# A hybrid attention, RWKV and expert-retrieval trunk: another order and timetable of the mixing work between the gathers, and two more gathers ahead of GpSimd's own operations

## The chip, the cores and the metric

The kernel runs on one core of a Trainium2 chip, in one launch. The metric is device time in microseconds from start to end of the program, as a median of runs. Engines are TensorE (PE), VectorE (DVE), ScalarE (ACT), GpSimd (POOL) and SyncE (SP); each works through its own queue of instructions in order, and semaphores tie the queues together.

## The reference

Two layers act on 256 tokens of width 1024. Each layer:

```
h = rmsnorm(x);  f = h @ w_in + b_in            # 2592 columns
attn = rmsnorm(swa_sink_attention(f[:768]))      # 8 query heads, 2 key heads, chunks of 64, window of 2 chunks
rw   = rwkv7_mix(f[768:])                        # token shift, low-rank gates, delta-rule state, group norm, bonus
x = x + concat(attn, rw) @ w_out
x = x + peer(rmsnorm(x))                         # 8 heads: top 16 of 128 + 128 keys, top 16 of 256 pairs
gate = sigmoid(rmsnorm(x) @ ple_gate)
x = x + (p @ ple_proj) * gate
```

`peer` picks, for every token and head, 16 of 16384 experts; each has a row of 1024 numbers `u` and a row of 1024 numbers `v`. It adds `gelu(u . h) * gate * v` over the 128 experts of a token. So each token fetches 128 rows of 8 KB per layer. A last RMSNorm ends the kernel.

## The kernel before

**Units and slots.** The 256 tokens are two blocks of 128, one token to a partition. With two layers that makes four units, u = 0 to 3 (`UNITS`, `BLOCKS`): unit u is block u % 2 of layer u // 2. Each unit has 128 slots (`SLOTS`), one for each expert of a token. A slot is one indirect gather of 128 rows of 8 KB (1 MB) by GpSimd (L497) into one of `NB` = 7 buffers `gath`; a dot product with the normalised row on VectorE (L1353, `dot_made`); gelu, weight and a diagonal matrix `diag` on ScalarE (L791, L767, L771, `diag_made`); and the sum over experts on TensorE, two 128x512 products with that diagonal (L2022, recorded as four matmuls), which ends with the semaphore `spent`. The gather of slot n waits until slot n - 7 is spent.

**Mixing between the slots.** The first layer's mixing for all 256 tokens comes first, with nothing beside it (to about 205 us). From then on the slots run through, and all else is put between them. While the slots of unit u + 1 run, the engines do `tail(u)` (the end of unit u: adding the experts' sum, the gate and the per-layer input) and, for u = 0 and 1, `mix(u)`: the whole mixing of the second layer for block u, with the first ranking of that block's experts. So unit 1 carries mix(0) and unit 2 carries mix(1).

**The timetable.** The dict `AT` (L73) gives each operation's slot. On each engine `at(name)` calls that engine's `upto(u + 1, AT[name])`, which issues the engine's part of every slot below that number; then comes the operation. Each engine's order is thus fixed: an operation at slot t stands ahead of the engine's part of slot t. Names on TensorE: `tiles(name)` also puts in the input projection's 21 tiles (L2092, 16 matmul records each), tile p at slot `inp` + p; `a_up`, `w_up`, `g_up` are the low-rank products (L2141, L2147, L2154) that share PSUM bank 6; `sc0`, `sc1` the attention scores (L2114), `pt0`, `pt1` the transposes of the weights (L2127), `pv` the product with the values (L2168), `kss` and `rn` the sums and the spreading of the key norms (L2162, L2174), `bonus` (L2178), `tok0` to `tok2` and `prod0`, `prod1` the turns and products of the chunks, `level` the steps of a triangular inverse (every `period` = 3 slots), `chunk0` and `chunk1` the scan over two chunks of 64, `out0` and `out1` the output projection's rows. ScalarE's `..._out`, `lora_in`, `exps`, `decay` take results from PSUM with or without a function; some functions need another activation table, which is an instruction of its own in the trace (ACT_TABLE_LOAD). VectorE has `lg0`, `lg1` (logits and maxima), `mix_lora` to `mix_v` (the token shift), `csum`, `kmax`, `ao`, `ao_ms`, `kkn`, `arbt`, `ao_n`, the group norms and the ranking (`keys`, `pairs`, `experts`).

**GpSimd.** It issues the gathers and raises small tensors to the power -1/2: `norm` (for `rstd`), the key norms at `kmax` (L516), the attention norm at `ao_ms` (L519) and the group norms' roots, `inverse_roots(b, 0)` at `chunk1` and `inverse_roots(b, 1)` at `chunk1` + 6 (L504). Its `upto` runs ahead of the timetable by gathers (L490). VectorE's `group_norm(cc, 0)` makes the variance, `group_norm(cc, 1)` waits for the root and multiplies (L1542).

**The regular ranking** of the heads within a unit is on VectorE behind slots with n % 16 of 2, 6, 10, 14 (units 0 and 1) or 5, 7, 9, 14 (units 2 and 3). In units 2 and 3 TensorE also makes the queries of the next head behind every slot 16h (L2004, 32 matmul records) and its scores two slots later (L2012).

**Weight slabs.** SyncE streams slabs of 1 MB into a ring of 4 in the order of `STREAM`, which is sorted by slots of `AT`; slab q is loaded when slab q - 4 has been used. Slab 7 of `w_in` (tile 17 on) takes the place of the low-rank slab, which `g_up` uses last.

Of the kernel before, what the change touches and what calls it, by code (L numbers as in the profile page):

```python
# [61 lines left out]
def fills(layer, n):  # L62
# [106 lines left out]
def hybrid_encoder(nc, x, w_slabs, experts, gain_ffn, vecs, consts, p_t, g_final, out):  # L169
    with ExitStack() as ctx:  # L170
# [279 lines left out]
        def _(pool):  # L450
# [81 lines left out]
        def _(act):  # L532
# [297 lines left out]
            def mix(b, at):  # L830
# [37 lines left out]
                act.activation(xwb[0:64], fmB[0:64, T_LORA], ACT.Tanh).then_inc(lora_in, 1)  # L868
                tiles_out("a_out")
                act.wait_ge(lora_ps, 3 + 3 * b + 1)  # L870
                act.activation(xgb[:], fmB[:, T_GATE:T_GATE + 2], ACT.Sigmoid)
                for t in range(4):
                    ins = act.activation(avB[:, t], PS[:, 6, t * P:(t + 1) * P], ACT.Sigmoid, bias=V[:, C_A0 + t:C_A0 + t + 1])
                ins.then_inc(gates_ready, 1)
# [7 lines left out]
                tiles_out("w_out")  # L882
                act.wait_ge(lora_ps, 3 + 3 * b + 2)
                for t in range(4):
                    ins = act.activation(swB[:, t], PS[:, 6, t * P:(t + 1) * P], ACT.Sigmoid, bias=V[:, C_W0 + t:C_W0 + t + 1])
# [90 lines left out]
        def _(dve):  # L976
# [417 lines left out]
            def mix(b, at):  # L1394
# [149 lines left out]
                for cc in range(2):  # L1544
# [912 lines left out]
```

## Time and profile before

| | us |
|---|---|
| median of 3 runs | 1748.3 |
| lowest and highest | 1748.11, 1749.08 |
| the profiled execution, its own time | 1749.08 |
| its span, first to last instruction | 1747.3 |
| PE busy (matmuls) | 1525.5 (87%) |
| DVE busy | 1156.2 (66%) |
| ACT busy | 800.3 (46%) |
| POOL busy | 627.0 (36%) |
| gathers, 512 | 536.90 MB |
| weights and other loads | 102.39 MB |

A slice of the page is a fortieth of the span, 43.7 us. Busy shares are means over stages with different limits; the windows and timelines below look at single stages. Slots start at about 212 us (unit 0), 545 (unit 1), 931 (unit 2) and 1363 us (unit 3), by VectorE's first dot of each; the last slot ends at about 1712 us.

### The profile page before, as it was taken

Reading aid. Unit: us, or ns where it says so; the run is one execution under the profiler, and the core shown is the slowest. Engines: PE = TensorE matmul, PEld = TensorE weight load, DVE = VectorE, ACT = ScalarE, POOL = GpSimd, SP = SyncE. Lnnn points to the kernel's source line nnn. Section 1 sums busy time; section 2 is a strip of 40 time slices with the busy share of each in tenths; the row PEclk is TensorE's granted clock in tenths of the full one; section 3 lists DMA queues with packets and bytes.
Section 4 is the critical chain, followed back from the end, with each engine's and each line's share of the span. In section 5 each row is a group of like instructions: output and inputs, shape, how many; then the busy total and the mean of one; then the engine's idle time right before and its main releaser. Section 6 shows DMA issues by size and latency. Waiting matters only on the chain.

```text
span 1747.3 us, 24266 instructions
## 1 busy us (share of the span) xinstructions
PE 1525.5 (87%) x8788; PEld 857.9 (49%) x8788; DVE 1156.2 (66%) x2834; ACT 800.3 (46%) x2263; POOL 627.0 (36%) x559
## 2 busy tenths in 40 slices
PE   8999688888988898999979998989987988788885
PEld 7988444444433366454434466645542443333422
DVE  5676677777777556878676456567765657666652
ACT  5563444444445447444344435544343444444442
POOL 0010244444454332345344321333444434444440
PEclk9999899999999999999999999999998999999998
DMA  7312499999999999999999997999999999999991
GB/s 304 122 50 75 155 426 427 427 427 421 427 423 427 427 426 381 373 400 393 426 417 427 427 426 297 380 357 361 398 393 393 426 428 426 419 421 427 426 427 55
DMA packets 88820, 640.76 MB, mean 367 GB/s; under 512 B 9856, under 2 KB 9984, under 8 KB 11392
## 3 DMA queue, kind: packets, MB, share of 16 engines
q0 software_dynamic: 73728, 536.90, 74.6%
q1 hardware_dynamic: 14976, 102.39, 14.4%
q8 instruction: 64, 1.05, 0.2%
q14 instruction: 52, 0.43, 0.1%
HBM read 638.20 MB, written 1.05 MB: 366 GB/s over the span
## 4 chain that ended last, share of the span: by engine, by line
PE 47%; DMA 23%; DVE 19%; ACT 7%; issue 2%; POOL 1%; SPq 0%; ACTq 0%; POOLq 0%; DVEq 0%
PE PS L2022 25%; DMA gath<-in_experts,idx 22%; DVE gath L1353 7%; PE PS L1650 4%; PE PS L2092 3%; PE PS L2068 3%; PE PS L2314 2%; ACT diag L771 2%; PE PS L2004 1%; ACT stat L767 1%; PE PS L1666 1%; DMA ring<-in_w_slabs 1%; DVE onehot L1327 1%; DVE picked L1329 1%; DVE chosen L1330 1%
## 5 line engine op out<-in xcount | busy, mean ns | idle before, releaser
L2022 PE MATMUL PS<-gath,diag 128*128 128x512 f32 x2048 | 989.6, 622 | 184.4 <-ACT diag L771 182.9
L497 POOL DMA_INDIRECT gath<-in_experts,idx x512 | 587.3, 1147 | 860.8 <-PE PS L2022 783.6
L1353 DVE CUSTOM_DVE_ANT_0 gath<-gath,xn 128x1024 f32<-128x1024 f32 x512 | 618.1, 1223 | 339.4 <-DMA gath<-in_experts,idx 335.7
L2022 PEld LDWEIGHTS PS<-gath,diag 128*128 128x128 f32 x2048 | 375.4, 195 | 686.6 <-issue 347.5
L791 ACT ACTIVATE stat<-hid 128x1 f32<-128x1 f32 x512 | 103.5, 202 | 606.7 <-DVE hid L1353 600.3
L771 ACT ACTIVATE diag<-cst,stat 128x128 f32<-128x128 f32 x512 | 205.6, 402 | 48.3 <-ACT stat L767 1.5
L767 ACT ACTIVATE stat<-stat,gate 128x1 f32<-128x1 f32 x512 | 150.8, 294 | 18.6
L2092 PEld LDWEIGHTS PS<-hB,ring 128*128 128x128 f32 x672 | 85.2, 200 | 27.3 <-issue 27.1
L1650 PE MATMUL PS<-hTh,high 128*128 128x256 f32 x296 | 89.6, 303 | 2.9 <-DVE hTl L1009 2.4
L2092 PE MATMUL PS<-hB,ring 128*128 128x128 f32 x672 | 85.6, 283 | 6.4 <-DMA ring<-in_w_slabs 6.4
L1650 PE MATMUL PS<-hTh,low 128*128 128x256 f32 x296 | 83.3, 281 | 0.0
L1650 PE MATMUL PS<-hTl,high 128*128 128x256 f32 x296 | 83.2, 281 | 0.0
L988 DVE TENSOR_TENSOR low<-ring,high 128x1024 fp32r<-128x1024 f32 x45 | 54.5, 1221 | 19.4 <-ACT high L545 19.3
L2004 PEld LDWEIGHTS PS<-hQ,ring 128*128 128x128 f32 x512 | 59.7, 192 | 7.7 <-issue 7.7
L2068 PE MATMUL PS<-ring,hB 128*128 128x512 f32 x128 | 60.6, 606 | 1.8 <-ACT hB L818 1.8
L2004 PE MATMUL PS<-hQ,ring 128*128 128x128 f32 x512 | 59.7, 275 | 0.0
L1650 PEld LDWEIGHTS PS<-hTh,high 128*128 128x128 f32 x296 | 55.7, 188 | 7.2 <-DVE low L988 3.6
L1650 PEld LDWEIGHTS PS<-hTl,high 128*128 128x128 f32 x296 | 55.8, 188 | 2.9 <-issue 2.9
L465 POOL TENSOR_SCALAR stat<-stat 128x1 f32<-128x1 f32 x14 | 6.4, 458 | 138.6 <-ACT xn L555 138.6
L1650 PEld LDWEIGHTS PS<-hTh,low 128*128 128x128 f32 x296 | 55.7, 188 | 0.0
L545 ACT CAST high<-ring 128x1024 fp32r<-128x1024 f32 x45 | 46.7, 1045 | 8.0 <-PE PS L1666 6.2
L1353 DVE DVE_READ_ACCUMULATOR2_ANT hid<- 128x1 f32 x512 | 42.3, 83 | 0.0
(415 smaller groups left out, 1485.5 us busy)
## 6 DMA issues: line engine op xcount, KB each, us to landing
ring<-in_w_slabs SPq DMA_DIRECT2D x92, 1024.0 KB
gath<-in_experts,idx POOLq DMA_INDIRECT x512
gffn<-in_gain_ffn SPq DMA_DIRECT2D x3, 512.0 KB, 5.7
xres<-in_x SPq DMA_DIRECT2D x2, 512.0 KB, 4.4
out<-xn SPq DMA_DIRECT2D x2, 512.0 KB, 7.4
cst<-in_consts SPq DMA_DIRECT2D x1, 680.0 KB, 10.7
p_raw<-in_p_t SPq DMA_DIRECT2D x1, 512.0 KB, 15.3
gfin<-in_g_final SPq DMA_DIRECT2D x1, 512.0 KB
```

Of the source, the lines that this page charges most:

```text
L497: pool.indirect_dma_start(gath[:, n % NB], None, experts[n // (TB * SLOTS)], bass.IndirectOffsetOnAxis(ap=idx[:, tb, h, k:k + 1], axis=0)) ...
L545: act.copy(high[:, tile.count % DEEP], raw(tile.slab, tile.half)).then_inc(part_hi, 1)
L767: act.activation(c, c, ACT.Copy, scale=gate[:, u % TB, h, k:k + 1]).then_inc(hid_gated, 1)
L771: act.activation(diag[:, n % ND], ident, ACT.Copy, scale=c).then_inc(diag_made, 1)
L791: act.activation(hgel[:, n % ND:n % ND + 1], hid[:, n % (TB * SLOTS):n % (TB * SLOTS) + 1], ACT.Gelu).then_inc(gel_made, 1)
L988: dve.tensor_tensor(low[:, b], raw(tile.slab, tile.half), high[:, b].bitcast(F32), ALU.subtract).then_inc(low_dve, 1)
L1353: dve.tensor_tensor_reduce(out=half_row, in0=half_row, in1=xn[:, v % TB], scale=1.0, scalar=0.0, op0=ALU.mult, op1=ALU.add, accum_out=hid[ ...
L1650: ins = mm(dst, w[:, b, ks], h[:, k], start=n == 0, stop=n == 3 * KT - 1)
L2004: ins = mm(PS[:, 7, c * P:(c + 1) * P], w[:, c * D + k * P:c * D + (k + 1) * P], hQ[:, k], start=k == 0, stop=k == KT - 1, skip_group_chec ...
L2022: ins = mm(PS[:, 2 * (v % TB) + s], diag[:, n % ND], gath[:, n % NB, D + 512 * s:D + 512 * (s + 1)], start=n % SLOTS == 0, stop=n % SLOTS ...
L2068: ins = mm(PS[:, 2 * tb + n], hB[:, k], w[:, k % 2 * D + n * 512:k % 2 * D + (n + 1) * 512], start=k == 0, stop=k == KT - 1, skip_group_ch ...
L2092: ins = mm(PS[:, 4 + p % 2, 0:P], w[:, m % 2 * D + k * P:m % 2 * D + (k + 1) * P], hB[:, k], start=k == 0, stop=k == KT - 1)
```

## The change

Three things. GpSimd's `upto` issues gathers up to `t + NB` rather than `t + NB - 2` before an operation placed at slot t. The timetable moves: the input tiles begin at slot 25 rather than 23, and from the triangular inverse on everything is 2 to 4 slots earlier. And operations change places within engines: on TensorE `pt0` before `w_up`, `pt1` before `g_up`, `pv` before `kss`, `aoT` before `tok0`; on ScalarE the gate sigmoid of `xgb` at `lora_in` rather than at `a_out`, the sigmoid of `avB` behind the exponentials, that of `swB` behind the copy of `pt0`, the copy of `pt1` before `decay`; on VectorE `ao_ms` and `ao_n` earlier in the order, and the first group norm's second part at `chunk1` rather than at `chunk1` + 2.

```diff
@@ AT
-    summed=2, rows_tr=3, squared=3, rows=5, gate=6, sigmoid=15, proj=15, gated=18,
-    square=18, xn=20, tr=20, hT=22, inp=23, evac=25,
-    mix_lora=34, mix_k=38, mix_r=43, mix_v=46,
-    vt=30, vt_out=32, sc0=32, lg0=34, sc1=34, lg1=36, exps=38, pt0=39, pt0_out=41, pt1=41, pt1_out=43, pv=43, ao=45, ao_sq=45, ao_ms=47,
-    ao_n=49, aoT=49, aoT_out=51,
-    lora_in=35, a_up=35, a_out=37, w_up=37, w_out=39, g_up=39, g_out=41, csum=41, decay=42,
-    kss=41, kmax=43, rn=44, kkn=46, bonus=47, bonus_v=49, arbt=48,
-    tok0=47, tok0_out=49, tok1=49, tok1_out=51, prod0=51, tok2=52, tok2_out=54, mask0=54, prod1=54, mask1=57, xinit=57, xinit_out=59,
-    level=59, period=3, chunk0=76, chunk1=82, yT=90, ym=92, out0=87, out1=93, added=98,
-    square2=98, xn2=100, tr2=100, hT2=102, hn=103, q=102, q_out=105, s=105, s_out=107, keys=108, pairs=109, experts=110, exp0=110, gates=112)
+    summed=2, rows_tr=3, squared=4, rows=5, gate=7, sigmoid=16, proj=17, gated=18,
+    square=20, xn=22, tr=23, hT=24, inp=25, evac=26,
+    mix_lora=36, mix_k=40, mix_r=44, mix_v=48,
+    vt=32, vt_out=33, sc0=33, lg0=35, sc1=35, lg1=37, exps=38, pt0=39, pt0_out=41, pt1=41, pt1_out=43, pv=43, ao=45, ao_sq=46, ao_ms=47,
+    ao_n=49, aoT=49, aoT_out=51,
+    lora_in=37, a_up=37, a_out=39, w_up=39, w_out=41, g_up=41, g_out=42, csum=43, decay=44,
+    kss=42, kmax=44, rn=45, kmod=45, kkn=47, bonus=48, bonus_v=50, arbt=49,
+    tok0=48, tok0_out=50, tok1=50, tok1_out=51, prod0=51, tok2=52, tok2_out=53, mask0=53, prod1=54, mask1=55, xinit=55, xinit_out=57,
+    level=57, period=3, chunk0=73, chunk1=79, yT=87, ym=89, out0=84, out1=89, added=94,
+    square2=95, xn2=97, tr2=97, hT2=99, hn=101, q=100, q_out=102, s=102, s_out=104, keys=105, pairs=106, experts=107, exp0=107, gates=109)
@@ GpSimd, upto
-                while done[0] < min(SLOTS * u + t + NB - 2, SLOTS * (u + 1)) or t == SLOTS and done[0] < SLOTS * (u + 1):
+                while done[0] < min(SLOTS * u + t + NB, SLOTS * (u + 1)):
@@ ScalarE, mix (order of the parts)
-    lora_in: tanh(xwb) | a_out: sigmoid(xgb), sigmoid(avB) | exps | w_out: sigmoid(swB) | pt0_out | g_out | decay | pt1_out | ao_sq
+    lora_in: tanh(xwb), sigmoid(xgb) | exps | a_out: sigmoid(avB) | pt0_out | w_out: sigmoid(swB) | g_out | pt1_out | decay | ao_sq
@@ ScalarE, chunks
-                    at(f"chunk{cc}", 3)
+                    at(f"chunk{cc}", 2)
                     act.wait_ge(sa_ps, 8 + 2 * (2 * b + cc + 1))
...
-                    at(f"chunk{cc}", 5)
+                    at(f"chunk{cc}", 4)
@@ VectorE, mix (order of the parts)
-    ao | kkn | mix_v, rk | ao_ms | arbt | ao_n | bonus_v
+    ao | ao_ms | kkn | mix_v, rk | ao_n | arbt | bonus_v
@@ VectorE, chunks
                     group_norm(cc, 0)
                     if cc == 0:
-                        at("chunk1", 2)
+                        at("chunk1")
                         group_norm(0, 1)
@@ TensorE, mix (order of the parts)
-    a_up | w_up | pt0 | g_up | pt1 | kss | pv | rn | bonus | tok0 | aoT | tok1
+    a_up | pt0 | w_up | pt1 | g_up | pv | kss | rn | bonus | aoT | tok0 | tok1
```

The lines with bars sum up moved blocks of code whose instructions are the same. `kmod=45` is a new name that nothing reads. The number of each kind of computing instruction stays the same, but for the table loads that follow from ScalarE's order.

## Rows read from the trace of the kernel before

**Rows 1.** The page: GB/s of each slice, and the gathers' queue.

```profile
GB/s 304 122 50 75 155 426 427 427 427 421 427 423 427 427 426 381 373 400 393 426 417 427 427 426 297 380 357 361 398 393 393 426 428 426 419 421 427 426 427 55
...
q0 software_dynamic: 73728, 536.90, 74.6%
```

**Rows 2.** Windows: from:to, length, busy (instructions), granted clock, DMA share, GB/s.

```profile
1060.00:1100.00 40.00, 33.83 (x192) 25.35 (x191) 24.07 (x75) 28.95 (x70) 7.90 (x8) 0.91 0.75 286
...
1140.00:1250.00 110.00, 102.46 (x982) 57.34 (x981) 78.13 (x201) 45.37 (x135) 43.90 (x38) 1.00 0.97 365
...
730.00:830.00 100.00, 97.48 (x948) 51.04 (x947) 80.92 (x206) 47.28 (x137) 45.54 (x40) 1.00 0.99 395
```

**Rows 3.** The chain of waits, 1060 to 1130 us: start, us, what.

```profile
1065.54 0.42 ACT xgb L871
...
1069.60 1.28 ACT L880
1070.89 4.04 ACT lgB L880 x16
1075.05 1.28 ACT L791
...
1093.68 1.72 PE PS L2022 x4
1095.40 1.78 PE PS L2092 x16
```

**Rows 4.** Timeline of TensorE, unit 2: start, us, instructions, [idle before, releaser].

```profile
1045.30 1.98 PE L2022 MATMUL PS<-gath,diag 128*128 128x512 f32 x4
...
1077.42 3.78 PE L2022 MATMUL PS<-gath,diag 128*128 128x512 f32 x4 [2.99 <-ACT diag L771]
...
1091.66 2.02 PE L2092 MATMUL PS<-hB,ring 128*128 128x128 f32 x16 [3.18 <-DMA ring<-in_w_slabs]
```

**Rows 5.** The chain of waits between `rn` and slot 46 of unit 2.

```profile
1112.32 0.70 DVE kkB L1471
...
1113.77 0.70 DVE fmB L1411
...
1116.81 1.14 DVE gath L1353
...
1119.07 1.99 PE PS L2022 x4
```

**Rows 6.** Timeline of GpSimd in unit 2.

```profile
1047.56 0.97 POOL L497 DMA_INDIRECT gath<-in_experts,idx  x1 [3.82 <-PE PS L2022]
...
1244.70 1.94 POOL L504 TENSOR_TENSOR stat<-stat 128x4 f32<-128x4 f32 x1 [2.14 <-DVE stat L1539]
1246.83 1.00 POOL L497 DMA_INDIRECT gath<-in_experts,idx  x1 [0.19 <-issue]
```

**Rows 7.** Timeline of VectorE: the first group norm's product in unit 2.

```profile
1227.09 0.47 DVE L1542 TENSOR_TENSOR ycB<-ycB,stat 128x256 f32<-128x256 f32 x1
```

**Rows 8.** Timeline of VectorE behind `kss` and at `arbt`, unit 2.

```profile
1098.89 0.17 DVE L1454 TENSOR_SCALAR stat<-PS 128x8 f32<-128x8 f32 x1 [11.60 <-PE PS L2162]
...
1102.38 1.22 DVE L1353 CUSTOM_DVE_ANT_0 gath<-gath,xn 128x1024 f32<-128x1024 f32 x1
...
1119.57 0.69 DVE L1486 SCALAR_TENSOR_TENSOR arB<-kkB,weB 128x512 f32<-128x512 f32 x1
...
1121.98 1.22 DVE L1353 CUSTOM_DVE_ANT_0 gath<-gath,xn 128x1024 f32<-128x1024 f32 x1
```

**Rows 9.** Timeline of VectorE behind the second scores, unit 2.

```profile
1057.28 1.42 DVE L1427 SCALAR_TENSOR_TENSOR lgB<-cst,PS 128x256 f32<-128x256 f32 x4 [6.63 <-PE PS L2114]
...
1061.41 1.22 DVE L1353 CUSTOM_DVE_ANT_0 gath<-gath,xn 128x1024 f32<-128x1024 f32 x1
```

**Rows 10.** Timeline of VectorE: ranking at slots 108 to 110, both ends.

```profile
1305.70 0.49 DVE L1286 MAX8 topv<-scA 128x8 f32<-128x128 f32 x2 [3.25 <-ACT scA L781]
...
1317.41 1.22 DVE L1353 CUSTOM_DVE_ANT_0 gath<-gath,xn 128x1024 f32<-128x1024 f32 x1
```

More of the change, by code:

```diff
@@ L867, in mix @@
                 act.wait_ge(mixed, 1 + 4 * b + 1)
[L868 to L874, printed above, removed]
+                act.activation(xwb[0:64], fmB[0:64, T_LORA], ACT.Tanh)
+                act.activation(xgb[:], fmB[:, T_GATE:T_GATE + 2], ACT.Sigmoid).then_inc(lora_in, 1)
                 tiles_out("exps")
@@ L881, in mix @@
                 act.activation(asink[:, b * NH:(b + 1) * NH], asink[:, b * NH:(b + 1) * NH], ACT.Exp).then_inc(p_ready, 1)
-                tiles_out("w_out")
-                act.wait_ge(lora_ps, 3 + 3 * b + 2)
+                tiles_out("a_out")
+                act.wait_ge(lora_ps, 3 + 3 * b + 1)
                 for t in range(4):
-                    ins = act.activation(swB[:, t], PS[:, 6, t * P:(t + 1) * P], ACT.Sigmoid, bias=V[:, C_W0 + t:C_W0 + t + 1])
+                    ins = act.activation(avB[:, t], PS[:, 6, t * P:(t + 1) * P], ACT.Sigmoid, bias=V[:, C_A0 + t:C_A0 + t + 1])
                 ins.then_inc(gates_ready, 1)
@@ L892, in mix @@
                     act.copy(PTB[:, :, 0], PS[:, T0:T0 + 2].rearrange("p a (h q) -> p (a h) q", h=4)).then_inc(pT_ready, 1)
+                tiles_out("w_out")
+                act.wait_ge(lora_ps, 3 + 3 * b + 2)
+                for t in range(4):
+                    ins = act.activation(swB[:, t], PS[:, 6, t * P:(t + 1) * P], ACT.Sigmoid, bias=V[:, C_W0 + t:C_W0 + t + 1])
+                ins.then_inc(gates_ready, 1)
                 tiles_out("g_out")
@@ L2142, in mix @@
                 ins.then_inc(lora_ps, 1)
+                transpose_weights("pt0", 0)
                 tiles("w_up")
@@ L2148, in mix @@
                 ins.then_inc(lora_ps, 1)
-                transpose_weights("pt0", 0)
+                if b:
+                    transpose_weights("pt1", 1)
                 tiles("g_up")
@@ L2155, in mix @@
                 ins.then_inc(lora_ps, 1)
-                if b:
-                    transpose_weights("pt1", 1)
+                tiles("pv")
+                pe.wait_ge(pT_ready, 6 + 2 * b + 1)
+                for h in range(NH):
+                    for s in range(b + 1):
+                        ins = mm(PS[:, T0, h * HD:(h + 1) * HD], PTB[:, h, s], vtB[:, s, HD * (h // 4):HD * (h // 4 + 1)], start=s == 0, stop=s == b)
+                ins.then_inc(pv_ps, 1)
                 tiles("kss")
@@ L2163, in mix @@
                 ins.then_inc(kss_ps, 1)
-                tiles("pv")
-                pe.wait_ge(pT_ready, 6 + 2 * b + 1)
-                for h in range(NH):
-                    for s in range(b + 1):
-                        ins = mm(PS[:, T0, h * HD:(h + 1) * HD], PTB[:, h, s], vtB[:, s, HD * (h // 4):HD * (h // 4 + 1)], start=s == 0, stop=s == b)
-                ins.then_inc(pv_ps, 1)
                 tiles("rn")
@@ L2178, in mix @@
                 mm(PS[:, 6], ones2, rkB[:].rearrange("p t q -> p (t q)"), start=True, stop=True).then_inc(bonus_ps, 1)
+                at("aoT")
+                pe.wait_ge(ao_normed, 1 + b + 1)
+                for k in range(4):
+                    ins = pe.transpose(PS[:, T0 + 1, k * P:(k + 1) * P], aoB[:, k * P:(k + 1) * P], ident)
+                ins.then_inc(aoT_ps, 1)
                 def token_order(n, src):
@@ L2201, in mix @@
                 token_order(0, fmB[:, 8:12])
-                at("aoT")
-                pe.wait_ge(ao_normed, 1 + b + 1)
-                for k in range(4):
-                    ins = pe.transpose(PS[:, T0 + 1, k * P:(k + 1) * P], aoB[:, k * P:(k + 1) * P], ident)
-                ins.then_inc(aoT_ps, 1)
                 at("tok1")
```

20 lines of the change are left out of this document (10 added, 10 removed).

## The prediction

> **What bounds the kernel now.** Read the page's slices first. From the fifth slice on the DMA engines move 421 to 428 GB/s in nearly all slices; that is their ceiling here. The 512 gathers carry 536.9 MB, so one gather costs 1.05 MB / 427 GB/s = 2.46 us of DMA [rows 1]. The slices below the ceiling lie at 655 to 830 us and at 1050 to 1350 us: the stretches in which mix(0) and mix(1) are interleaved with the slots of units 1 and 2 (call them so). Adding up (427 - rate)/427 x 43.7 us over these dips gives about 16 us lost in unit 1 and 42 in unit 2. Nothing else of size can be won, and the same places are where time can be added.
>
> Next, the windows: where the rate is low, TensorE is the busy engine. From 1140 to 1250 it is busy 102 of 110 us, from 730 to 830 97 of 100, both at full granted clock, while the rate falls to 365 and 395 GB/s [rows 2]. So from about slot 22, where the tiles of the input projection begin, to about slot 95, TensorE's in-order queue sets the time: the 7 gather buffers are full and a gather starts only when a slot is spent. Elsewhere DMA sets it. A stall of PE between slots 22 and 95 costs its whole length; outside, it is hidden by the buffers as long as it is shorter than what they hold.
>
> Last, the timelines, for the length of things. In the chain a tile on PE takes 1.78 us and a slot 1.72 [rows 3]. PE stalls in unit 2: 2.99 us before slot 38 for ScalarE's `diag` (the four matmuls of that slot then take 3.78 us where those of another take 1.98), 3.18 us before tile 17 for a weight slab [rows 4], and 3.2 us before slot 46 (its chain is in [rows 5]). Unit 1 has the same three places.
>
> **The change, part by part.**
>
> *GpSimd's horizon.* Ahead of an own operation placed at slot t, GpSimd issued gathers up to t+4; the last of these needs slot t-3 spent. Now it issues up to t+6, which needs slot t-1 spent. It no longer holds back two ready gathers while it waits for VectorE, but its operation can't start before PE has finished slot t-1. Who waits for it then?
>
> (A) `inverse_roots(b, 0)` stands at chunk1 = 79. VectorE does `group_norm(0, 0)` at chunk0+6 = 79 and `group_norm(0, 1)`, which waits for the roots, at chunk1, also 79 (before: 82 and 84, two dots between). VectorE's dot 79 is behind that wait, and PE has nothing to do between slots 78 and 79 (the scan of chunk1-1 is ahead of slot 78). So a closed loop: slot 78 ends on PE; 0.28 until GpSimd starts gather 85 (1045.30 + 1.98 against 1047.56), 1.0 for it, 0.19 of hand-over, 1.94 for the power [rows 4, 6]; 0.19 more and 0.47 for the normalisation [rows 7]; from the dot's start through ScalarE to the slot on PE 2.26 (1116.81 to 1119.07) [rows 5]. Together 6.3 us of PE stall, once per unit: **+12.5**. No such stall is there before. The bounds: if the two or three loaded buffers hide half, +6; if the clock falls behind the gap as it did at 1077 us, 1.8 to 2 us more each time, so +16.5.
>
> For the other GpSimd operations the loop is open: `rn` at 45 has slot 44 and two tiles on PE against 3.5 us; `ao_n` at 49 has slots 47 and 48; `xn` at 22 and `xn2` at 97 stall PE by some 2 us each, but where DMA sets the time. Those cost nothing; if that cover is gone, 2 us each in each unit, 8 in all.
>
> (B) `kss` moves behind `pv` on PE (slot 43), `kmax` on VectorE to 44. Before, VectorE waited 11.6 us for `kss`, but PE had slots 41 and 42, two tiles and `pv` ahead of slot 43. Now slot 44 waits: `kmax` to the next dot 3.49 us [rows 8] and 2.26, 5.8 in all, against a slot and a tile, 3.5: stall 2.3. In return mix_v moves behind dot 47. The old stall was 6.75 us (1112.32 to 1119.07) against two slots, 3.44, so 3.3 [rows 5], and it is nearly gone: the two products in front of dot 47 leave 0.3. mix_v's and rk's 3.04 us (1113.77 to 1116.81) come before dot 48; PE has slots 45 to 47 and `bonus` meanwhile, but no longer `tok0`, which now stands behind `aoT` at 49: 7.9 us against 6.5 leave 1.4, and 0.2 ahead of `bonus`. In unit 2 that makes 2.3 + 0.3 + 1.6 = 4.2 for 3.3. In unit 1, where no queries of 3.6 us stand behind slot 48, the four products of `arbt` (1119.57 to 1121.98, 2.41 us [rows 8]) and `ao_n` before dot 49 leave 0.7 more. **+2.5**.
>
> (C) Scores to exponentials. `sc1` to `exps` was 34 to 38, now 35 to 38; the gate sigmoid of `xgb` comes before slot 37. From the end of `sc1` ScalarE needs: tile 11's end at 3.5 us, an evacuation and the tanh (0.6, estimated from the sigmoid's 0.42), load 1.28, sigmoid 0.42, load 1.28, slot 37's three operations 0.9: 8.0. Then another evacuation and what took 1069.60 to 1077.42 before: load, exponentials 4.04, load, slot 38's operations [rows 3, 4]: 16.1. VectorE's path is shorter (4.13 us to its first dot [rows 9]). PE has three slots, three tiles and `a_up`: 11.6. Stall 4.5 where it was 3.0: +1.5 in each unit, **+3**. Two more table loads, for `avB` and `swB`, lie at slots 39 to 41 while PE has a tile, `pt0` and `w_up` and cost nothing; uncovered, 2.6 us per unit. The load takes 1.28 us and the exponential starts 0.01 us behind it [rows 3]. The Trainium skill, "ScalarE: Activation LUTs", section What ACT_TABLE_LOAD costs, adds a drain of about 1.38 us to each load of 1.283; the trace has the load and not the drain as a separate price, and with it the four loads in this stretch would make the stall some 5 us longer both before and after.
>
> The slab wait stays: slab 7 still takes the place of the slab that `g_up` frees, one slot before its tile.
>
> (D) Fewer slots under the mix. It begins at slot 25 in place of 23 and ends three slots earlier. Where PE sets the time a slot costs 1.72 us, where DMA does 2.46; PE's mix work is the same. Each of 5 slots that leaves the PE stretch costs up to 0.74 us: 3.7 per unit if PE is the limit up to both edges, nothing if the edges are waits. I take 2.5: **+5** (0 to 7.4).
>
> (E) The ranking of the next block moves from slots 108 to 110 to 105 to 107, onto the regular ranking of slots 103 and 105. Keys, pairs and experts with their dots take 1305.70 to 1317.41, 11.7 us [rows 10], and already stalled PE. I take **+2** (0 to 5).
>
> (F) Gathers no longer held at slots 52 and 93 (GpSimd waits 2.14 us for its second root and starts the gather after 1.94 more [rows 6]): worth something only where PE waits for landings, near slot 93. **-2** (0 to -5).
>
> Sum: 12.5 + 2.5 + 3 + 5 + 2 - 2 = 23. The profiled execution took 1749.1 (span 1747.3), so 1772; it was 0.8 above the median, so **1771**.
>
> **Rivals.**
>
> *Faster.* The gathers that GpSimd held back are what mattered, and the loop of (A) isn't closed: PE reaches slot 79 late enough that VectorE has already passed. Then A is nil, (F) gives its full 5, D is 0, and the stall of 3.3 at slot 46 goes in both units while slot 44's is covered: -6.6 - 5 + 3 = about -9, **1740**. It decides when the loop costs less than about 2 us per unit. For it speaks the rate of 286 GB/s at 1060 to 1100 [rows 2]; against it, that no PE gap between slots 50 and 90 ends on a gather. The Trainium skill, "Trainium Kernel Development and Optimization", section Best Practices, has it as "Double-buffer for performance: Overlap DMA with compute"; by that rule more gathers in flight pay. The trace agrees only outside the PE-bound stretch.
>
> *Half hidden.* The loop forms, but the loaded buffers take half, and D and E are near 0: 6 + 2.5 + 3 - 2 = +9.5, **1758**.
>
> *Clock.* Each 6 us gap lets the clock fall: A at 16.5, D at its upper end, F nil: 16.5 + 2.5 + 3 + 7.4 + 2 = +31, **1779**.
>
> *No difference.* Gains and losses cancel: **1748**.
>
> **Numbers.** Forecast 0.42, half hidden 0.2, clock 0.15, faster 0.17, none 0.06. A measurement can tell 0.2% (3.5 us) from no change. So slower 0.77, same 0.06, faster 0.17. The range leaves out most of the faster case and the worst of the clock case: 1744 to 1785.
>
> **What would show it.** In the profile after: a PE gap of about 6 us before slot 79 in both units, with GpSimd's power and VectorE's `ycB` product in its chain; a gap of about 2.3 behind `kss` and none of 3.2 behind `rn`; a gap of 4 to 5 before slot 38; the dips of the DMA rate deeper than 16 and 42 us together by about 20. The forecast is wrong if the gap at slot 79 is short, if VectorE's later couplings (`level`, `chunk`) lose stalls that I left as they are, or if the DMA stretches lengthen.

## The result: 1793.6 us, 45 us slower, and the profile after

| | before | after |
|---|---|---|
| median of 4 runs each, on the same chip, us | 1748.2 | 1793.6 |
| lowest and highest | 1747.39, 1749.08 | 1788.99, 1799.81 |
| ratio, with its 95% interval | | 1.0262 [1.0230, 1.0294] |
| profiled execution, its span | 1747.3 | 1792.0 |
| PE busy | 1525.5 | 1536.1 |

The forecast was 1771 in a range of 1744 to 1785. The sign is right; the size, 23 us, is half of the 45 us measured.

The page of the kernel after, the lines that answer to [rows 1], with the line of its groups for the slots' matmuls (busy, mean ns of one, idle before them and its releaser):

```profile
GB/s 297 119 49 103 178 427 427 426 427 422 427 426 426 411 405 321 331 374 342 420 382 427 426 426 292 351 342 343 329 389 410 427 427 402 419 427 411 427 427 62
...
q0 software_dynamic: 73728, 536.90, 73.6%
...
L2022 PE MATMUL PS<-gath,diag 128*128 128x512 f32 x2048 | 995.5, 623 | 221.6 <-ACT diag L771 220.2
```

The same bytes are gathered. Worked out as in the forecast, (427 - rate)/427 x 44.8 us, the dips come to 40 us in unit 1 (slices 14 to 20) and 56 in unit 2 (25 to 31); the same sum over [rows 1] gives 17 and 42. So about 37 us of the 45 are lost under the mixes, and unit 1 lost more than unit 2.

To see in which stretch, cut both traces at the same work: PE's first matmul of slots 22, 56 and 96 of unit 1, 22, 56 and 96 of unit 2, and 22 of unit 3. These are the windows before (length, busy time and instructions of PE, PEld, DVE, ACT and POOL, granted clock, DMA share, GB/s):

```profile
614.81:740.74 125.93, 117.83 (x735) 79.31 (x736) 85.66 (x229) 65.47 (x183) 38.41 (x36) 0.97 0.96 392
740.74:854.12 113.38, 109.72 (x948) 56.15 (x947) 82.23 (x209) 51.34 (x149) 48.75 (x43) 1.00 1.00 403
854.12:1007.24 153.12, 132.24 (x390) 62.02 (x388) 103.28 (x263) 72.01 (x219) 63.73 (x60) 0.99 1.01 424
1007.24:1149.06 141.82, 131.01 (x832) 91.53 (x832) 87.40 (x229) 68.03 (x188) 40.88 (x36) 0.96 0.92 368
1149.06:1274.98 125.92, 118.32 (x1019) 64.46 (x1020) 82.67 (x209) 52.16 (x153) 47.94 (x42) 1.00 0.97 375
1274.98:1438.32 163.34, 141.36 (x417) 66.67 (x416) 103.63 (x261) 70.49 (x213) 67.78 (x60) 0.94 0.99 408
```

And the same six after:

```profile
617.52:756.57 139.05, 124.57 (x784) 83.57 (x784) 87.83 (x233) 70.02 (x195) 39.25 (x35) 0.96 0.91 354
756.57:874.89 118.32, 110.19 (x908) 55.00 (x907) 81.00 (x207) 50.36 (x149) 48.42 (x44) 0.99 0.95 368
874.89:1034.62 159.73, 131.70 (x382) 61.46 (x380) 103.60 (x263) 69.09 (x210) 61.98 (x60) 0.98 0.99 414
1034.62:1185.08 150.46, 135.44 (x879) 93.93 (x879) 88.73 (x232) 72.15 (x199) 37.29 (x36) 0.97 0.90 354
1185.08:1316.79 131.71, 118.73 (x978) 62.96 (x979) 81.23 (x208) 51.54 (x154) 46.51 (x44) 0.99 0.92 345
1316.79:1481.04 164.25, 138.57 (x417) 66.48 (x415) 103.61 (x261) 69.30 (x212) 61.64 (x60) 0.96 1.00 414
```

Read each pair as length less length, and the idle time of PE as length less busy. Slots 22 to 56 cost +13.1 and +8.6 us (idle +6.4 and +4.2, busy +6.7 and +4.4). About half of the added busy time is work that moved in: 40 matmuls of the inverse's first level came from behind slot 56 (1.85 us in each unit) and 8 transposes of the normalised row from ahead of slot 22 (1.04 us in each). Slots 56 to 96, which hold slot 79, cost +4.9 and +5.8, nearly all of it idle time (+4.5 and +5.4), although those 40 matmuls left them. The stretch from slot 96 to the next slot 22, where DMA sets the time, costs +6.6 once and +0.9 once; no term of the forecast had that. The six add up to 40.0 of the 44.7 us between the spans.

The timeline of PE in unit 2 after, only instructions with idle time ahead of them (start, us, [idle before, releaser]):

```profile
1101.93 3.78 PE L2022 MATMUL PS<-gath,diag 128*128 128x512 f32 x4 [4.28 <-ACT diag L771]
1125.57 3.47 PE L2092 MATMUL PS<-hB,ring 128*128 128x128 f32 x16 [3.07 <-DMA ring<-in_w_slabs]
1142.99 1.98 PE L2022 MATMUL PS<-gath,diag 128*128 128x512 f32 x4 [2.47 <-ACT diag L771]
...
1155.86 1.98 PE L2022 MATMUL PS<-gath,diag 128*128 128x512 f32 x4 [1.13 <-ACT diag L771]
...
1262.08 3.49 PE L2022 MATMUL PS<-gath,diag 128*128 128x512 f32 x4 [5.01 <-ACT diag L771]
...
1349.65 3.78 PE L2022 MATMUL PS<-gath,diag 128*128 128x512 f32 x4 [5.61 <-ACT diag L771]
1356.64 13.55 PE L2022 MATMUL PS<-gath,diag 128*128 128x512 f32 x27 [3.21 <-ACT diag L771]
```

The gaps stand where the forecast put them: slot 38 (4.28; 3.42 in unit 1), the slab wait (3.07), slot 44 behind `kss` (2.47; 2.48 in unit 1), slot 48 (1.13), slot 79 (5.01; 5.00 in unit 1); the 3.2 us behind `rn` [rows 5] is gone. Where it had "already stalled PE" by some 2 us at a time, the ranking now has gaps of 5.6 and 3.2. Look also at the durations: the slab's tile takes 3.47 us where it took 2.02 behind the same wait in [rows 4], and slot 79 takes 3.49 where a slot takes 1.98.

The chain of waits around slot 79 in unit 2 after (start, us, what):

```profile
1255.15 1.93 PE PS L2022 x4
1257.08 0.26 issue
1257.34 0.96 POOL gath L497
1258.30 0.03 issue
1258.32 1.05 POOL stat L504
1259.38 0.02 issue
1259.40 0.42 DVE ycB L1542
1259.82 1.14 DVE gath L1353
...
1261.00 0.21 ACT stat L791
...
1261.24 0.30 ACT stat L767
...
1261.62 0.41 ACT diag L771
...
1262.08 3.49 PE PS L2022 x4
```

It is the closed loop of term A, member by member: slot 78's end, gather 85, the power, the product, dot 79, slot 79. It took 5.0 us and not 6.3, mainly because the power took 1.05 and began 0.03 behind the gather, where [rows 6] had 1.94 and 0.19.

### The profile page after: what moved, and what is told of

It is laid out like the page before. It is cut to its first block, busy times and chain, and to the rows that moved or that the text cites. A ratio compares the mean times of both kernels' runs of the same rounds, so it can differ in the third digit from the quotient of the medians.

```text
span 1792.0 us, 24270 instructions
## 1 busy us (share of the span) xinstructions
PE 1536.1 (86%) x8788; PEld 860.2 (48%) x8788; DVE 1157.0 (65%) x2834; ACT 800.5 (45%) x2267; POOL 612.8 (34%) x559
## 3 DMA queue, kind: packets, MB, share of 16 engines
q8 instruction: 64, 1.05, 0.2%
HBM read 638.20 MB, written 1.05 MB: 357 GB/s over the span
## 4 chain that ended last, share of the span: by engine, by line
PE 44%; DMA 23%; DVE 18%; ACT 10%; issue 3%; POOL 1%; ACTq 0%; SPq 0%; POOLq 0%; DVEq 0%
PE PS L2022 23%; DMA gath<-in_experts,idx 22%; DVE gath L1353 7%; PE PS L2092 4%; PE PS L1650 4%; ACT diag L771 2%; PE PS L2068 1%; ACT stat L767 1%; PE PS L2315 1%; PE PS L2004 1%; PE PS L1666 1%; DMA ring<-in_w_slabs 1%; ACT stat L791 1%; PE PS L2271 1%; DVE picked L1329 1%
## 5 line engine op out<-in xcount | busy, mean ns | idle before, releaser
L497 POOL DMA_INDIRECT gath<-in_experts,idx x512 | 581.2, 1135 | 962.3 <-PE PS L2022 868.6
```

The lines of the kernel that those rows point to most:

```text
L497: pool.indirect_dma_start(gath[:, n % NB], None, experts[n // (TB * SLOTS)], bass.IndirectOffsetOnAxis(ap=idx[:, tb, h, k:k + 1], axis=0)) ...
```

## The experiments

The kernel before ran again beside each; its medians there were 1748.1 to 1749.3. In the table, ratios are to it, with 95% intervals. Differences between experiments are of medians unless the ratio is named. The rows with the new timetable, or with everything later, are the kernel before with nothing but `AT` changed.

| kernel | median us | ratio |
|---|---|---|
| change, group norm back at chunk1 + 2 | 1786.2 | 1.0210 [1.0197, 1.0224] |
| change, horizon NB - 2 | 1775.8 | 1.0162 [1.0138, 1.0185] |
| change, horizon NB - 1 | 1780.0 | 1.0162 [1.0140, 1.0183] |
| change, horizon NB - 1 and chunk1 + 2 | 1775.6 | 1.0152 [1.0127, 1.0177] |
| before, horizon NB and group norm at chunk1 | 1764.9 | 1.0096 [1.0081, 1.0110] |
| before, horizon NB | 1754.7 | 1.0039 [1.0022, 1.0056] |
| before, horizon NB - 1 | 1747.9 | 0.9995 [0.9987, 1.0004] |
| before, horizon NB - 3 | 1752.9 | 1.0025 [1.0015, 1.0035] |
| before, whole new timetable | 1777.0 | 1.0163 [1.0150, 1.0176] |
| new timetable, ranking old | 1778.7 | 1.0174 [1.0155, 1.0194] |
| new timetable, first part old | 1760.5 | 1.0070 [1.0052, 1.0089] |
| new timetable, old from tok1_out on | 1773.2 | 1.0145 [1.0126, 1.0164] |
| new timetable, old from tok1_out on, norm and transposes old too | 1770.2 | 1.0113 [1.0093, 1.0133] |
| before, first part new alone | 1767.6 | 1.0116 [1.0095, 1.0137] |
| before, all two slots later | 1750.4 | 1.0013 [1.0000, 1.0026] |
| all two slots later, attention at its old slots | 1759.4 | 1.0061 [1.0049, 1.0074] |
| all two slots later, `kss` and all behind it at their old slots | 1762.4 | 1.0083 [1.0064, 1.0102] |

**Which part of the change.** First the change was cut in two. One kernel has the loop's two edits and nothing else:

```diff
-  while done[0] < min(SLOTS * u + t + NB - 2, SLOTS * (u + 1)) or t == SLOTS and done[0] < SLOTS * (u + 1):
+  while done[0] < min(SLOTS * u + t + NB, SLOTS * (u + 1)):
...
-  at("chunk1", 2)
+  at("chunk1")
   group_norm(0, 1)
```

> The kernel before with only the two parts that close the loop: the horizon of NB and the group norm's second part at chunk1 (slot 82 there). Closed loop: a gap of about 5 us before slot 82 of units 1 and 2, 1748 + 10 to 13 = 1758 to 1761. If the deeper horizon wins elsewhere what the loop costs: 1748 to 1752. If the horizon costs in other places too: 1770.

Measured 1764.9, +15.8. The other has the new numbers of `AT` alone, with the old horizon and the old order in the code of each engine:

```diff
-    summed=2, rows_tr=3, squared=3, rows=5, gate=6, sigmoid=15, proj=15, gated=18,
+    summed=2, rows_tr=3, squared=4, rows=5, gate=7, sigmoid=16, proj=17, gated=18,
...
```

> The kernel before with the new timetable alone: order of the parts in the code, ScalarE's and VectorE's offsets in the chunks and GpSimd's horizon as before. If the timetable carries what the loop doesn't explain (denser mix, ranking upon ranking): about 1748 + 25 = 1773, with gaps of 6 to 9 us at slots 105 to 108. If the order of the parts carries it: 1748 to 1755.

Measured 1777.0, +27.9. Together +43.7, against +45.4 for the whole change. So two thirds of the loss is in the timetable, one third in the horizon with the group norm, and the new order within the engines adds nothing that these numbers can tell. The last follows by subtraction. A kernel below comes near to a direct comparison: the change with both of the loop's edits undone has the new order and the new timetable, at 1775.6, against 1777.0 for the new timetable in the old order.

**The loop from the other side.** The changed kernel with one of its edits undone at a time.

```diff
-  at("chunk1")
+  at("chunk1", 2)
   group_norm(0, 1)
```

> The changed kernel with one thing undone: the first group norm's second part stands at chunk1 + 2 = 81 again, so two dots lie between it and the first part. Theory of the closed loop (A of the prediction): the 5.0 us gaps of TensorE before slot 79 go, and with them about 1.5 us of lower clock each; 1793.6 - 13 = about 1780. Rival (the loop's stall is only brought forward, since GpSimd's root is late for slot 81 too, or since other stages lose what is won): 1788 to 1794.

Measured 1786.2: 7.4 of the 45 came back, about half of what was expected. The placing undoes only a part of the loop: VectorE still waited 9.1 us in all for the roots, against 13.4 after.

```diff
-  while done[0] < min(SLOTS * u + t + NB, SLOTS * (u + 1)):
+  while done[0] < min(SLOTS * u + t + NB - 2, SLOTS * (u + 1)) or t == SLOTS and done[0] < SLOTS * (u + 1):
```

> The changed kernel with GpSimd's horizon of NB - 2 restored and all else as changed. Closed loop alone: as the last kernel, about 1780, since the root is then raised as soon as its variance is there. Rival 1, the deeper horizon costs in other places too (norms at slots 4 and 20, key norms, attention norm): 1765 or less. Rival 2, held gathers matter more: above 1785, with VectorE waiting for landings behind slots 52 and 93.

Measured 1775.8: 17.8 came back, more than the placing gives. The six executions fall into two groups: 1769.6 to 1771.3 us at a mean granted clock of 0.967 to 0.970, and 1780.2 to 1781.8 at 0.956 to 0.962. So the median is uncertain by some us, and the same kernel's time goes with its clock. The horizon alone in the kernel before:

> The kernel before with only GpSimd's longer gather horizon; group_norm(0, 1) stays two slots behind chunk1. With both edits the time was 15.8 us above before. Theory (the closed loop needs both): two dots lie between the roots' place and their use, so about two of the 6 us stalls' slots are covered, and 0 to 4 us are left: 1748 to 1753. Rival (the horizon costs by itself, at every own operation of GpSimd, as it gave back 17.8 us when it was undone in the changed kernel and the placing only 7.4): about 8 us or more, 1756 to 1760, with gaps of PE before slots other than the one of the group_norm.

Measured 1754.7, +5.6, just under the rival's range and above the theory's. Its trace says where the waits are. VectorE waited 11.2 us for the group norms' roots (before: 0.9), 2.0 for the attention norm (before: none), 15.4 for the norms of rows (before: 9.6), and never for the key norms. Most of the added wait is thus on the same line of the group norm, though two dots lie between its parts. Then the horizon's size was swept, with NB - 3 in one kernel and NB - 1 in the same place in a second:

```diff
-  while done[0] < min(SLOTS * u + t + NB - 2, SLOTS * (u + 1)) or t == SLOTS and done[0] < SLOTS * (u + 1):
+  while done[0] < min(SLOTS * u + t + NB - 3, SLOTS * (u + 1)) or t == SLOTS and done[0] < SLOTS * (u + 1):
```

> The kernel before with a horizon shorter by one gather (NB - 3). A horizon longer by two cost 5.6 us by itself. Theory (each gather ahead of GpSimd's own operation lengthens a wait that somebody is behind): the same slope gives -1 to -3, 1746 to 1748. Rival (at NB - 2 no own operation waits longer than its readers can, and a shorter horizon only holds ready gathers back): 1749 to 1755.

> The kernel before with a horizon longer by one gather (NB - 1). Theory (a cost per gather): about half of the 5.6 us that two cost, 1751 to 1753. Rival (a threshold: the loop closes only with the last gather): 1748 to 1750.

NB - 3 gives +3.6, NB - 1 gives -1.4, with a ratio whose interval holds 1, and NB +5.6. The theory of a cost per gather, which stood in both expectations, falls: the first gather more is free, the last one costs. With it the last gather ahead of an operation at slot t needs slot t - 1 spent; with one less it needs slot t - 2, and PE has a slot in hand. The same in the changed kernel, once as it is and once with the group norm two slots behind chunk1 again:

```diff
-  while done[0] < min(SLOTS * u + t + NB, SLOTS * (u + 1)):
+  while done[0] < min(SLOTS * u + t + NB - 1, SLOTS * (u + 1)):
```

> The changed kernel with the horizon NB - 1: one gather less ahead of GpSimd's own operations. Its horizon of NB cost 17.8 us against NB - 2. Theory (the threshold found in the kernel before, where NB - 1 cost nothing and NB 5.6): all of it comes back, 1773 to 1778. Rival (a cost per gather): half comes back, 1783 to 1786.

> As the last, and group_norm(0, 1) two slots behind chunk1 again: both edges of the loop of term A undone while everything else of the change stays. Theory (the loop needs the last gather alone, so the placing adds nothing once the horizon is NB - 1): as a_nb6, within 2 us. Rival (the placing costs by itself): 3 to 7 us less than a_nb6.

The ratios are 1.0162 for NB - 1 and for NB - 2 alike, and 1.0152 with the group norm moved back too. The medians are 1780.0, 1775.8 and 1775.6, with runs that spread over 10 to 12 us in each, so a few us between them are not resolved; the 14 to 18 us to the change are. The trace says the same. Asked for the line of the power, the kernel after answers with its instructions and who waited for it (us, times):

```profile
L504 POOL TENSOR_TENSOR stat<-stat x4: 1038/1040/1055, 820.6 to 1284.1; 128x4 f32<-128x4 f32 x4
...
  DVE ycB L1542: 13.4, 4
```

In the kernel before:

```profile
L504 POOL TENSOR_TENSOR stat<-stat x4: 1194/1936/1937, 805.8 to 1244.7; 128x4 f32<-128x4 f32 x4
...
  DVE ycB L1542: 0.9, 1
```

And in the change with the horizon NB - 1:

```profile
  DVE ycB L1542: 4.0, 2
```

VectorE waited 0.9 us in all for the roots before, 13.4 after, 4.0 with one gather less, and PE's gap of 5.0 us before slot 79 is 1.5 there, in both units. The windows of slots 56 to 96 in that kernel, to be held against 118.32 and 131.71 after:

```profile
755.55:869.11 113.56, 108.58 (x907) 54.51 (x906) 82.18 (x210) 50.33 (x149) 49.52 (x44) 1.00 0.98 384
...
1177.06:1303.88 126.82, 117.36 (x979) 62.51 (x979) 82.55 (x211) 51.53 (x154) 45.70 (x44) 1.00 0.96 359
```

Both are within 1 us of before, so little is left of what the loop cost.

**The timetable, by its end.** In the kernel before with the new timetable, the ranking of the next block was put back:

```diff
-    square2=95, xn2=97, tr2=97, hT2=99, hn=101, q=100, q_out=102, s=102, s_out=104, keys=105, pairs=106, experts=107, exp0=107, gates=109)
+    square2=98, xn2=100, tr2=100, hT2=102, hn=103, q=102, q_out=105, s=105, s_out=107, keys=108, pairs=109, experts=110, exp0=110, gates=112)
```

> The kernel before with the new timetable, but xn2, the queries, scores and ranking of the next block stay at their old slots (keys 108, pairs 109, experts 110). Measured with all of the new timetable: 1777.0. Theory of the forecast (E costs 2): 1775. Theory from the gaps at slots 106 and 107 after (E costs 8 to 10): 1767 to 1769. If the ranking's place costs nothing and its gaps are given back by the full buffers: 1777.

Measured 1778.7 against 1777.0: nothing comes back that the medians show. The intervals are wide enough to hide the 2 us that were forecast. The gaps of 5.6 and 3.2 us before slots 106 and 107 are real, and no cost of theirs could be found; in the two profiled executions the stretch from slot 96 of unit 1 to slot 22 of unit 2 takes 157.3 us with the ranking put back and 161.4 without (153.1 before). Then everything from `tok1_out` on was put back (`tok2`, `level`, `chunk0` to `added`, and the ranking), so that nothing ends earlier:

> The kernel before with the new timetable up to slot 51 alone (input projection, mix tiles, scores, loras, kss to tok1); everything from tok2 on, and the ranking, keep their old slots. The whole new timetable alone costs 27.9 us. Theory (the front and the stretch of slots 40 to 51 carry the cost: products, evacuations and ScalarE's work crowded towards slot 44): 15 to 22 of the 28 stay, 1763 to 1770. Rival (D: the loss is the shorter stretch under the mix): nothing ends earlier here, fewer than 4 us stay, 1748 to 1752. Rival (E: the ranking on the regular ranking): 1748 to 1754.

Measured 1773.2: 24 of the 28 us remain, and that stretch takes 156.1. And the reverse, only the first part old:

> The kernel before with the new timetable, but its first part (gates, projection, input norm, transposes, mix tiles, scores, loras up to decay) stays at the old slots; kss, kmax, rn, kkn, bonus, arbt and all behind them are new. All of the new timetable: 1777.0. Theory (the later mix tiles and evacuations, which push two tiles and ScalarE's evacuations into slots 40 to 48, carry 10 or more of the 28): 1762 to 1767. Rival (the cost lies in the products' order and the earlier end): 1772 to 1777.

Measured 1760.5: 16.5 come back.

**The timetable, by its start.** Only the first part new, all behind it old. Its operations move by one to three slots, most of them by two:

```diff
-    square=18, xn=20, tr=20, hT=22, inp=23, evac=25,
-    mix_lora=34, mix_k=38, mix_r=43, mix_v=46,
-    vt=30, vt_out=32, sc0=32, lg0=34, sc1=34, lg1=36, exps=38, pt0=39,
-    lora_in=35, a_up=35, a_out=37, w_up=37, w_out=39, g_up=39, g_out=41, csum=41, decay=42,
+    square=20, xn=22, tr=23, hT=24, inp=25, evac=26,
+    mix_lora=36, mix_k=40, mix_r=44, mix_v=48,
+    vt=32, vt_out=33, sc0=33, lg0=35, sc1=35, lg1=37, exps=38, pt0=39,
+    lora_in=37, a_up=37, a_out=39, w_up=39, w_out=41, g_up=41, g_out=42, csum=43, decay=44,
```

> The kernel before with only the first part of the new timetable (gates, projection, input norm, transposes, mix tiles, scores, loras up to decay); kss and all behind it at the old slots. Measured so far: whole timetable +27.9 us, first part and kss to tok1 together +24.1, everything but this first part +11.4. Theory (the first part carries it by itself: two tiles more between slot 32 and kss, and gaps in front of the tiles): +12 to +20, 1761 to 1769. Rival (the first part costs only with the new order behind it, since kss at 42 meets pv and pt1): under +6, 1749 to 1755. Kss at 41 now comes only one slot behind the keys' tiles, so a new stall of a few us there may add to either.

Measured 1767.6: +18.3 by itself. Here an in-order effect has to be known. These kernels keep the old order of the code, and an operation can't go ahead of what is written before it. In the old order the exponentials (`exps`, slot 38) stand behind `a_out`, which is now at 39, and the copy of `pt1` (slot 43) behind `decay`, now at 44. So two results come a slot later than the timetable says, and PE waits for both (timeline of PE, unit 2, first part new alone):

```profile
1083.95 1.97 PE L2127 MATMUL PS<-cst,lgB 128*128 128x128 f32 x8 [4.09 <-ACT stat L881]
1112.53 7.09 PE L2168 MATMUL PS<-vtB,PTB 128*128 128x64 f32 x32 [4.35 <-ACT PTB L913]
```

The kernel with the whole new timetable in the old order has the same two waits (4.08 and 4.35). The change has neither: its new order takes them away, and it has the gaps before slots 38 and 44 in their place. The totals agree, 1777.0 and 1775.6, but the single waits of these kernels are not those of the change.

In the kernel that has only the slots up to `tok1` new, the norm and the transposes were put back (squared 3 to hT 22):

> As t_first (first part and kss to tok1 new, 1773.2), but the gates, the shared projection, the input norm and the transposes stay at their old slots (squared 3 to hT 22); the tiles still begin at 25. Theory (the gaps of 1 to 3.4 us that stand before slots 18 to 24 in the changed kernel come from these and are not hidden): 6 or more back, 1767 or less. Rival (those gaps lie where DMA sets the time and cost nothing, as the forecast had it): 1771 to 1775.

Measured 1770.2, between the two expectations, 3 us below by the medians and 5.6 by the ratios, whose intervals overlap. Its two windows of slots 22 to 56 are no shorter together. How much the gaps before slots 18 to 24 cost stays open.

The next kernel moves everything by two slots, from the sigmoid at 15 to the gates at 112, and crowds nothing:

```diff
-    square=18, xn=20, tr=20, hT=22, inp=23, evac=25,
+    square=20, xn=22, tr=22, hT=24, inp=25, evac=27,
...
-    kss=41, kmax=43, rn=44, kkn=46, bonus=47, bonus_v=49, arbt=48,
+    kss=43, kmax=45, rn=46, kkn=48, bonus=49, bonus_v=51, arbt=50,
...
```

> The kernel before with its whole timetable from the sigmoid at slot 15 to the gates at 112 moved two slots later, nothing brought closer together. The first part of the new timetable moved the tiles and what goes with them later by two alone and cost 18 us. Theory (crowding: it costs because the tiles come two slots nearer to kss, pt0, pv and the products, so that PE waits more and its clock falls): moving everything together costs little, 1747 to 1754. Rival (D as the forecast had it, turned to the front: a later start costs by itself, as fewer or other slots lie beside the tiles): 1760 or more.

Measured 1750.4, +1.8 beside its own before: moving the whole costs next to nothing. Moving the first part alone by about as much costs 18. It also leaves two slots fewer under the mix; at term D's upper price of 0.74 us each that is 3 us in both units. The rest comes of its work standing about two slots nearer to what reads it. Two kernels take the last one and crowd one reader each. The attention behind the scores back at its old slots:

```diff
-  exps=40, pt0=41, pt0_out=43, pt1=43, pt1_out=45, pv=45, ao=47, ao_sq=47, ao_ms=49, ao_n=51, aoT=51, aoT_out=53
+  exps=38, pt0=39, pt0_out=41, pt1=41, pt1_out=43, pv=43, ao=45, ao_sq=45, ao_ms=47, ao_n=49, aoT=49, aoT_out=51
```

> As b_late2 (everything two slots later, 1750.4), but the attention behind the scores (exps to aoT) back at its old slots: exps at 38 with the tiles and scores two slots later, sc1 at 36. Theory (the crowding that costs is scores against exponentials and pt0/pv, term C in a larger size): PE waits some 5 to 8 us before slot 38 in each unit, 1758 to 1768. Rival (the crowding that costs is the mix tiles against kss and the products): 1749 to 1753.

And `kss` and all behind it:

```diff
-    kss=43, kmax=45, rn=46, kkn=48, bonus=49, bonus_v=51, arbt=50,
+    kss=41, kmax=43, rn=44, kkn=46, bonus=47, bonus_v=49, arbt=48,
...
```

> As b_late2, but everything from kss on (products, tok, scan, ranking) back at its old slots, the attention left two slots later: kss at 41 with the keys' tiles at 40. Theory (the crowding that costs is the mix tiles against kss and the products): 1758 to 1768, with the gap before the slot behind kss. Rival (it is the attention): 1749 to 1753, since all behind kss is at its old place.

Measured 1759.4 and 1762.4: +9.0 and +12.0 on the kernel that is only late. Neither rival holds. Both couplings carry it, and their sum, 21, is near the 17 that lie between the kernel with the first part new and this one (1767.6 - 1750.4). The sum is rough: the second kernel crowds `kss` against the copy `g_out` by two slots, the first part alone by one, and in its unit 1 `kss` waits 4.4 us for that copy. The gap that was expected before slot 38 did not come: a wait of 1.9 us for the exponentials stands before `pt0` in slot 39. In the crowded kernels the loss takes another form. The windows of slots 22 to 56 in unit 2, first of the kernel that is only two slots late:

```profile
1007.80:1148.86 141.06, 128.70 (x832) 89.58 (x832) 88.73 (x230) 69.87 (x196) 41.55 (x36) 0.99 0.93 373
```

with the attention crowded:

```profile
1013.24:1160.87 147.63, 136.44 (x831) 94.06 (x831) 88.77 (x230) 68.34 (x195) 43.61 (x36) 0.93 0.89 358
```

with `kss` and the rest crowded:

```profile
1015.85:1162.43 146.58, 133.44 (x831) 92.20 (x832) 87.82 (x230) 69.46 (x196) 38.34 (x35) 0.95 0.89 354
```

and with the first part new alone:

```profile
1012.44:1163.20 150.76, 136.72 (x839) 95.39 (x840) 87.61 (x229) 68.30 (x195) 42.84 (x36) 0.93 0.84 337
```

The same work, 831 to 839 instructions, keeps PE busy 128.7, 136.4, 133.4 and 136.7 us, while the granted clock is 0.99, 0.93, 0.95 and 0.93. Idle time is 12.4, 11.2, 13.1 and 14.0. So with the attention crowded all of the 6.6 us is busy time. The row of `pv` above is the plainest: 32 matmuls take 7.09 us behind a gap of 4.35. In the kernel that is only late there is no wait, and the same 32 matmuls take half:

```profile
1110.53 3.68 PE L2168 MATMUL PS<-vtB,PTB 128*128 128x64 f32 x32
```

The gap costs 4.35 us and the matmuls behind it 3.41 more. But a longer gap is not needed for it. With the attention crowded `pv` has no gap ahead and takes 4.77 us, and no gap in unit 2 there is longer than the 3.3 us that the late kernel has too. So it is measured that crowding comes with a lower granted clock and slower matmuls; by what steps it brings them is not shown. How much of it falls in one execution changes: before, the clock in the windows of slots 22 to 56 was 0.97 and 0.96, and after 0.96 and 0.97, while the new timetable alone had 0.92 in unit 2.

## Why the forecast was wrong in size

**The split.** For the loop, A and F, the forecast had 12.5 - 2 = 10.5; the run of those edits alone gave 15.8. For the timetable and the order, B to E, it had 2.5 + 3 + 5 + 2 = 12.5; the timetable alone gave 27.9. So 5 of the missing 22 us are in the loop and 15 in the timetable; the other 2 are within the noise.

**A: the mechanism was right, and two misses in its size cancelled.** The loop is there in both units with the members that were named. The gap is 5.0 us and not 6.3, and the slot behind it takes 1.5 us more (3.49 against 1.98), which the forecast had only in its bound (1.8 to 2). That makes 6.5 per unit, 13 in all, against the 12.5 that were forecast without the slower slot. That the sum is so near is luck. The rival "half hidden" falls.

**"Those cost nothing" failed.** The forecast held the loop open for all of GpSimd's other operations. In the kernel before the horizon alone costs 5.6 us, with longer waits for the group norms' roots, the norms of rows and the attention norm, as listed above; what each of them costs was not separated. For the key norms, and in the change for the attention norm, it was right: nobody waited. Nor does the loop need both edits, as was expected ahead of that run: with two dots between the group norm's parts VectorE still waited 11.2 us for the roots, and in the change with the group norm's place restored 9.1. There the last gather costs 1786.2 - 1775.6 = 10.6 us by the medians, of kernels whose runs spread over 6 and 12 us. The forecast gave "8 in all if that cover is gone" and left it out.

**F: no gain was found.** The forecast had 2 us for gathers no longer held back. One gather more in flight is worth nothing measurable (0.9995), and two cost. The +3.6 of NB - 3 shows that more in flight is worth something up to NB - 2. The Trainium skill ("Trainium Kernel Development and Optimization", section Best Practices) advises under "Double-buffer for performance" to overlap DMA with compute. The faster rival read this as more gathers paying; the sweep bears that reading out up to NB - 2 and not beyond.

**B and C: the gaps were right and the price was not. This is the step that failed.** At slot 44 2.3 was forecast and 2.47 came; at slot 38 4.5, and 4.28 and 3.42 came; the gap behind `rn` went; slot 48 has 1.13 of the 1.6. The forecast added up these gaps, took what the old ones cost off, and put 5.5 us on crowding work and readers together. The stretch that holds them, slots 22 to 56, grew by 21.8 us in the two units: 10.6 of idle time, 5.8 of work that moved in (3.7 of it out of the stretch behind), and the rest, some 5, slower matmuls (the tiles took 2.9 us more, the slots 1.6). Without the moved work that is 16 us where 5.5 were forecast. Experiments on the kernel before put the same blame there: crowding the attention alone costs 9.0 us, and crowding what follows from `kss` alone 12.0. What the sum of named gaps leaves out are small gaps elsewhere (before slots 23, 24 and 54, some 1 us each) and the slower matmuls. The forecast put the clock into a rival and priced it at slot 79 alone, although [rows 4] had slower work in the stretch in question: slot 38 took 3.78 us behind its gap.

**D: neither shown nor refuted.** Its 5 us are 2 slots fewer at the start and 3 at the end. The kernel that is two slots late keeps the number of slots under the mix, so its 1.8 us don't test D. Ending earlier, with the ranking, is worth 3.8 us by the medians (1777.0 - 1773.2, with intervals that overlap), about what D says for 3 slots. But D is not what was missed: the kernel with the attention alone crowded has as many slots under the mix as the late one and loses 9.0. What costs most is how few slots lie between a result and its reader, not how few lie beside the mix. A piece that no term had is the work at the edge: the 8 transposes moved from ahead of slot 22 into PE's stretch, 1.04 us per unit.

**E: no cost that the medians show.** Put back, the ranking gave nothing, although its gaps grew to 5.6 and 3.2. In the windows from slot 96 to the next slot 22 the DMA share is 0.99 to 1.01, which is the cover for which the forecast gave `xn2` no cost; it could have used it here. Yet the forecast named a sign of being wrong that came true: a DMA stretch lengthened, the one behind unit 1 by 6.6 us. It is long in the traces with the new timetable's end (159.7 in the change, 161.4 with the timetable alone) and short in the one without (156.1; 153.1 before). Its cause was not tested further.

**The table loads.** Two more per unit lie behind the exponentials, as was said, and the order in which they come costs nothing that can be told: the timetable and the loop alone make up 43.7 of 45.4. The timeline of ScalarE after, where the gate sigmoid moved:

```profile
1089.47 0.30 ACT L868 ACTIVATE xwb<-fmB 64x128 f32<-64x128 f32 x1
1089.78 1.28 ACT L869 ACT_TABLE_LOAD   x1
1091.07 0.42 ACT L869 ACTIVATE xgb<-fmB 128x256 f32<-128x256 f32 x1
```

The load starts 0.01 us behind the tanh, and the sigmoid 0.01 us behind the load. The Trainium skill ("ScalarE: Activation LUTs", section What ACT_TABLE_LOAD costs) adds a drain of about 1.38 us to each load; these rows have no place for it on either side.

**What stays open.** How crowding brings the slower matmuls: in the change's profiled execution the mean granted clock of slots 22 to 56 is no lower than before (0.96 and 0.97 against 0.97 and 0.96). Whether the two crowded couplings cost the same in the change's own order, since both were crowded one at a time in the old order only. What the gaps before slots 18 to 24 cost, and what lengthened the stretch behind unit 1. And the engines' new order on the old timetable wasn't tried, since its products would have waited for tiles placed behind them. No kernel tried is faster than before by more than a measurement can tell; the nearest is the kernel before with the horizon NB - 1.

## What to carry to other kernels

When a timetable moves, count for each result the slots between its last producer and its first reader, before and after, and price every one that shrinks; moving the whole by two slots cost 2 us here, and moving its first part 18. Check it against the order of the code: in an in-order queue an operation comes no earlier than what is written ahead of it, whatever its own number says. Where an in-order engine issues transfers ahead of its own operations, more depth was free here until the last transfer waited for the work right before the reader; find that one transfer and stay one short of it. And where PE is the bound, price a stall at its length plus the slower work behind it, by a row that shows both.

## What was not expected of the hardware

GpSimd's power on 128x4 took 1.04 us when it followed a gather without a pause (four of four after), and 1.94 when GpSimd had waited for VectorE (three of four before, [rows 6]; the fourth, without a wait, took 1.19). The rule has exceptions: in the change with NB - 2 two took 1.03 behind waits of 0.72 and 1.14. With the horizon of NB the engine waited in the gather rather than in the operation, and the loop was 0.9 us shorter for it.

PE's 32 matmuls of `pv` took 3.68 us or 7.09, and 4.77 with no gap ahead. A tile of 16 took 2.02 or 3.47, behind gaps of like length (3.18 and 3.07 us). So the length of the gap ahead does not tell by itself which it will be.
